# Layer 1's recurrent branch: two decay buffers, a convolution split around the queries' copy, and the second gate's matmuls behind their unit's values

## What was changed

Four edits. (1) `RR` becomes two buffers, used by turns: piece t uses `RR[t % 2]`, and `RR[0]` is the storage of `wpo`. The first tanh of piece t waits for the scan and the squaring of piece t-2 instead of t-1. What used to follow from that wait for `II` is now a wait of its own: the second tanh waits for the multiply of the scan before (`m4`), which reads `II`. (2) As `wpo` is in use until the scan of piece 6, SP loads it only then, behind three weight loads instead of ahead of them. (3) `lru_conv` is issued in two parts, the queries' copy between them. (4) The second gate is issued behind the values of unit 6 instead of ahead of them.

```diff
-        RR = car.take([1024], F32)
+        RR = [wpo, car.take([1024], F32)]
...
                     x_away(3)
-                    norm_w(wpo, 1, 1, "wpo")
                     for i in (LX, L_OUT[1, 0], L_OUT[1, 1]):
                         load(i)
+                    sp.wait_ge(S["hh"], 7)
+                    sp.wait_ge(S["m1r"], 7)
+                    norm_w(wpo, 1, 1, "wpo")
...
                         if u == 4:
                             lru_gate(s + 1, 0)
-                        if u == 6:
-                            lru_gate(s + 1, 1)
                     ca_pv(s, u)
+                    if s < 7 and u == 6:
+                        lru_gate(s + 1, 1)
...
-                if t:
-                    act.wait_ge(S["hh"], t)
-                    act.wait_ge(S["m1r"], t)
-                e.activation(out=RR, in_=two(6 if t == 0 else 0), func=AF.Tanh, scale=0.5, bias=lbah[:, c:c + 1]).then_inc(S["rr"], 1)
+                if t >= 2:
+                    act.wait_ge(S["hh"], t - 1)
+                    act.wait_ge(S["m1r"], t - 1)
+                e.activation(out=RR[t % 2], in_=two(6 if t == 0 else 0), func=AF.Tanh, scale=0.5, bias=lbah[:, c:c + 1]).then_inc(S["rr"], 1)
...
                 act.wait_ge(S["c8"], 1)
+                if t:
+                    act.wait_ge(S["m4"], t)
                 e.activation(out=II, in_=two(6 if t == 0 else 0), func=AF.Tanh, scale=0.5, bias=lbxh[:, c:c + 1]).then_inc(S["ii"], 1)
...
-            def lru_conv(t):
+            def lru_conv(t, part):
                 c, ts = half(t)
+                if part:
+                    dve.wait_ge(S["xc2"], t + 1)
+                    e.scalar_tensor_tensor(out=XC, in0=XH[:, 2:1026], scalar=cw[:, c * 4 + 2:c * 4 + 3], in1=XC,
+                                           op0=ALU.mult, op1=ALU.add).then_inc(S["xc3"], 1)
+                    dve.wait_ge(S["xc3"], t + 1)
+                    e.tensor_copy(out=XCb, in_=XC).then_inc(S["xcb"], 1)
+                    return
...
                 if s < 7:
-                    lru_conv(s + 1)
+                    lru_conv(s + 1, 0)
+                if s < 6:
+                    ca_evac(hp, n0, 0)
+                if s < 7:
+                    lru_conv(s + 1, 1)
                 if s < 6:
                     lru_edge(s + 2)
-                    ca_evac(hp, n0, 0)
                     ca_evac(hp, n0, 1)
```

More of the change, by code:

```diff
@@ L519, in lru_a2 @@
                     pool.wait_ge(S["mg"], t)
-                e.tensor_tensor(out=MM, in0=RR, in1=RR, op=ALU.mult).then_inc(S["m1r"], 1)
+                e.tensor_tensor(out=MM, in0=RR[t % 2], in1=RR[t % 2], op=ALU.mult).then_inc(S["m1r"], 1)
             def lru_mg(t):
@@ L1329, in lru_i @@
                 act.wait_ge(S["c8"], 1)
+                if t:
+                    act.wait_ge(S["m4"], t)
                 e.activation(out=II, in_=two(6 if t == 0 else 0), func=AF.Tanh, scale=0.5, bias=lbxh[:, c:c + 1]).then_inc(S["ii"], 1)
                 act.wait_ge(S["rr"], t + 1)
-                e.activation(out=RR, in_=RR, func=AF.Exp, scale=c8h[:, c:c + 1], bias=c8h[:, c:c + 1]).then_inc(S["aa"], 1)
+                e.activation(out=RR[t % 2], in_=RR[t % 2], func=AF.Exp, scale=c8h[:, c:c + 1], bias=c8h[:, c:c + 1]).then_inc(S["aa"], 1)
             def lru_ln(t):
@@ L1716, in lru_conv @@
                 dve.wait_ge(S["xc0"], t + 1)
-                for jt, sem in enumerate((S["xc1"], S["xc2"], S["xc3"])):
+                for jt, sem in enumerate((S["xc1"], S["xc2"])):
                     e.scalar_tensor_tensor(out=XC, in0=XH[:, jt:jt + 1024], scalar=cw[:, c * 4 + jt:c * 4 + jt + 1], in1=XC,
@@ L1720, in lru_conv @@
                     dve.wait_ge(sem, t + 1)
-                e.tensor_copy(out=XCb, in_=XC).then_inc(S["xcb"], 1)
             def lru_in(t):
@@ L1740, in lru_scan @@
                     dve.wait_ge(S["mg"], t)
-                e.tensor_tensor_scan(out=HH, data0=RR, data1=MM, initial=(0.0 if t % 2 == 0 else hlast), op0=ALU.mult, op1=ALU.add).then_inc(S["hh"], 1)
+                e.tensor_tensor_scan(out=HH, data0=RR[t % 2], data1=MM, initial=(0.0 if t % 2 == 0 else hlast), op0=ALU.mult, op1=ALU.add).then_inc(S["hh"], 1)
             def ca_evac(hp, n, which):
@@ L1766, in ca_norm @@
                 e.tensor_tensor(out=mixT[po, s // 2, cols], in0=stage[s % 2][po, cols], in1=den[po, cols], op=ALU.mult).then_inc(S["cmx"], 1)
-            lru_conv(0)
+            lru_conv(0, 0)
+            lru_conv(0, 1)
             lru_edge(1)
```

## The program it belongs to

```
# C: 64-frame chunks, each query sees its own and 8 earlier chunks
s = einsum('bcqhd,bckhd->bchqk', qc, k_band) * 64 ** -0.5 + bias
o = einsum('bchqk,bckhd->bcqhd', softmax(where(valid, s, min)), v_band)
# D: causal depthwise convolution of width 4, two block-diagonal gates, a scan
xc = conv(x_in, conv_w) + conv_b
r = sigmoid(xb @ w_a + b_a)
i = sigmoid(xb @ w_x + b_x)
log_a = 8 * r * log_sigmoid(lam)
a = exp(log_a)
b = sqrt(-expm1(2 * log_a)) * (i * xc)
h[t] = a[t] * h[t-1] + b[t]
out = h * gelu(gate_in)
```

## Where the time went without the edit

| What | Value |
|---|---|
| Time, median of 3 runs (lowest, highest) | 1817.91 us (1813.39, 1916.59) |
| Profiled execution | 1818.78 us, span of its slowest core 1817.3 us |
| Spans of the eight cores | 1805.0 to 1817.3 us |
| Busy over the span: PE, ACT, DVE | 90%, 48%, 43% |
| Mean granted TensorE clock, slowest core | 0.969 of full |

### One profiled run, no edit

One profiled execution on the slowest core, in us unless ns is written; L12 is line 12 of the kernel. 1 busy time (PEld: TensorE's weight loads), 2 busy tenths in 40 slices (PEclk: granted clock), 3 DMA queues, 4 the chain that ended last, 5 costly groups with the idle time before them and its releaser, 6 DMA issues.

```text
span 1817.3 us, 25196 instructions; the slowest of 8 cores (1805.0 to 1817.3 us)
## 1 busy us (share of the span) xinstructions
PE 1635.0 (90%) x8244; PEld 768.6 (42%) x8408; DVE 789.0 (43%) x1061; ACT 867.9 (48%) x1621; POOL 102.4 (6%) x103
## 2 busy tenths in 40 slices
PE   2888889998899999999999988786799999999998
PEld 1344434443344444444444434343354444444443
DVE  3447774442673052340523255665595233141322
ACT  3545668889683051340523446777795122131321
POOL 0020000000020000000000020101000000000000
PEclk9889989999899999999999999998799999999999
DMA  9989999999996545464455000002324354453532
GB/s 240 130 99 105 136 133 109 111 106 181 158 157 191 153 164 159 153 204 153 158 179 184 24 1 1 1 1 93 98 94 168 142 206 151 162 196 141 209 143 112
DMA packets 81040, 241.14 MB, mean 133 GB/s; under 512 B 7681, under 2 KB 51986, under 8 KB 62482
## 3 DMA queue, kind: packets, MB, share of 16 engines
q1 hardware_dynamic: 32322, 183.59, 30.8%
q0 software_dynamic: 48592, 55.93, 26.6%
HBM read 272.84 MB, written 61.34 MB: 184 GB/s over the span
## 4 chain that ended last, share of the span: by engine, by line
PE 77%; ACT 8%; issue 6%; DVE 5%; DMA 4%; DVEq 0%; ACTq 0%; SPq 0%
PE psum L866 24%; PE psum L835 21%; PE psum L771 3%; PE psum L809 3%; PE psum L674 3%; PE psum L754 3%; PE psum L949 3%; PE psum L710 2%; PE psum L899 2%; DMA x_tm<-x 1%; PE psum L559 1%; PE psum L913 1%; DVE arena L1449 1%; ACT arena L1068 1%; PE psum L996 1%
## 5 line engine op out<-in xcount | busy, mean ns | idle before, releaser
L835 PE MATMUL psum<-hT,wbuf 128*128 128x512 bf16 x2004 | 443.3, 379 | 4.2 <-DVE arena L1627 2.0
L866 PE MATMUL psum<-wbuf,mixT 128*128 128x512 bf16 x2007 | 441.0, 379 | 2.2
L866 PEld LDWEIGHTS psum<-wbuf,mixT 128*128 128x128 bf16 x2048 | 200.2, 98 | 241.8
L835 PEld LDWEIGHTS psum<-hT,wbuf 128*128 128x128 bf16 x2048 | 199.3, 98 | 239.2 <-issue 2.0
L1650 DVE TENSOR_TENSOR mixT<-ftmp 128x512 bf16<-128x512 f32 x256 | 176.1, 691 | 245.9 <-ACT ftmp L1263 245.6
L1263 ACT ACTIVATE ftmp<-psum 128x512 f32<-128x512 f32 x256 | 151.9, 597 | 261.6 <-PE psum L835 259.9
L1209 ACT ACTIVATE arena<-psum,ncum_p 128x512 bf16<-128x512 f32 (+1 forms) x320 | 172.0, 654 | 31.6 <-PE psum L754 13.7
L809 PE MATMUL psum<-wbuf,mixT 128*128 128x512 bf16 x498 | 118.1, 390 | 2.0 <-issue 1.4
L771 PE MATMUL psum<-arena,x_tm 128*128 128x512 bf16 (+3 forms) x303 | 105.3, 348 | 12.6 <-ACT arena L1209 10.1
L1280 ACT ACTIVATE arena<-psum 128x512 bf16<-128x512 f32 x32 | 19.1, 597 | 199.4 <-PE psum L866 199.4
L1635 DVE TENSOR_TENSOR arena<-psum,arena 128x512 f32<-128x512 f32 x32 | 22.1, 691 | 199.3 <-ACT arena L1280 199.3
(11 more groups left out here) (184 smaller groups left out, 1834.5 us busy)
## 6 DMA issues: line engine op xcount, KB each, us to landing
wbuf<-wsb SPq DMA_DIRECT2D x139, 1024.0 KB, 5.8
wsb<-w_up POOLq DMA_DIRECT2D x16, 1024.0 KB, 43.9
wsb<-w_dn POOLq DMA_DIRECT2D x16, 1024.0 KB, 50.7
x_tm<-x SPq DMA_DIRECT2D x28, 512.0 KB, 16.8
xsp<-x_tm SPq DMA_DIRECT2D x15, 512.0 KB, 8.5
x_tm<-xsp SPq DMA_DIRECT2D x15, 512.0 KB, 14.1
wsb<-w_in POOLq DMA_DIRECT2D x7, 1024.0 KB, 37.7
out<-x_tm POOLq DMA_DIRECT2D x12, 512.0 KB, 7.0
```

The costliest lines, as they stand in the source:

```text
L835: ins = e.matmul(banks[(2, 0, 1)[f % 3]][:, :], lhsT=wb(i)[:, c, tok(f % 4)], rhs=hT[:, c, blk(n)], start=(c == 0), stop=(c == 7))
L866: ins = e.matmul(banks[4 + t4][:, :], lhsT=uT[:, f, tok(t4)], rhs=wb(i)[:, f8, :], start=(fg == 0 and f8 == 0), stop=(fg == 3 and f8 == 7))
```

## Expected

A once-a-pass wait for the scan, handed from VectorE to ScalarE to TensorE, set the pace. Savings of 1.2, 15.7 and 3.6 us took 1818.8 to 1798.3; 3.0 for the clock gave 1801 us (1797 to 1805, chance 0.60).

## On the chip

New time over old: 0.9892, so faster.

| | before | changed |
|---|---|---|
| Time, median of 4 runs on one chip (lowest, highest) | 1816.36 us (1813.39, 1916.59) | 1796.07 us (1794.94, 2054.58) |
| Ratio, 95% interval | | 0.9892 [0.9878, 0.9905] |
| Profiled execution, span of its slowest core | 1818.78 us, 1817.3 us | 1796.24 us, 1794.7 us |
| Mean granted clock, slowest core | 0.969 | 0.977 |

What follows compares the result with a forecast made beforehand.

Steps and rivals of the forecast that it cites:

- The wait and its removal: ScalarE's first tanh waits for the scan once a pass; two buffers let table load and tanh start 3.1 us earlier.
- Piece one: End of unit 5's exponentials to second tanh in each pass: forecast 4.7 us instead of 6.87.
- piece three: End of the receive of the next-but-one convolution input to the end of the next pass's unit 5: 9.28 us.
- piece two: Second tanh to end of the receive of the next-but-one convolution input, with ScalarE the bound: 13.02 us.
- The clock's term: TensorE falls to 1.2 GHz in half of the seven passes and pays 0.85 us each: 3.0 us.
- What a low clock costs later in the pass is mostly hidden: Only in the second pass did ScalarE wait for TensorE at the receive, 1.34 us; the third showed no idle time there.
- The rule on table switches: A drain of about 1.38 us beside each table load; seven loads losing idle cover give back 9.7 us: 1811.
- (a): Rival: TensorE's clock falls in every pass and stays low long, 13 us given back, 1811 us; chance 0.13.
- (b): Rival: the clock never falls and the first period is shorter still, 1794 to 1798 us; below 1797, chance 0.10.
- (c): Rival: a ScalarE table switch costs more behind work, seven times a fraction of 1.4 us, up to 1811; chance 0.04.
- (d): Rival: a late first gate or the multiply holds the second tanh, piece one 6 to 7 us, 1815 to 1819; chance 0.10.
- (e): Rival: slower, as shorter gaps leave TensorE at 1.2 GHz through most of a pass, some 1840 us; chance 0.03.

Runs made afterwards that it cites:

- filler: Unit 7's score matmuls issued eleven times over in the kernel before, five times in the changed one, in the first seven passes: 1811.26 and 1795.25 us.
- buffers-only kernel: The changed kernel with second gate and convolution put back, leaving two decay buffers, the second tanh's wait and the later weight row load: 1788.15 us, ratio 0.9841.
- unsplit kernel: The changed kernel with the convolution again in one piece ahead of the queries' copy: 1795.19 us, ratio 0.9888.

## Looking back

### Why the prediction came out as it did

**The wait and its removal: right.** Both waits went, and the load stands behind unit 5's exponentials or the first gate. Piece one was summed at 4.7 us and is 4.80 (4.83 in the fourth pass); piece three 9.28 and 9.28 (1145.56 to 1154.84). TensorE's gap, put at 2.3 us, is 1.94.

**The number: 5 us too high, and most of that is where the sum started.** 1796.07 us lies just under the 1797 to 1805 of the forecast and in the part given 0.10. I started from the profiled execution, 1818.8 us, whose slowest core came to the loop late (5.4 us later than the changed kernel's); three of the four runs of the kernel before took 1813.39 to 1817.91.

**The sum of the periods: within 2 us, by errors that offset.** Five periods were forecast at 135.0 us and took 133.8 (1079.63 to 1213.45): piece two was put at 13.0 throughout and is 12.6 in every other pass (1159.67 to the receive's end at 1172.26). The last period was forecast at 25.0 and took 26.6, the first pass saves 0.4 us (5.50 us from unit 5 to the second tanh, before 5.89) and not 1.2. Both of these are the clock, for which the forecast had a term of its own: with filler the last period is 24.9, and on cores whose clock stayed up the first pass saves 1.2 (31.35 against 32.57). Together this core saved 0.4 + 16.9 + 2.0 = 19.3 us between those marks, where 20.5 - 3.0 = 17.5 were forecast.

**The clock's term: right in size, wrong in where.** I charged half of seven passes with 0.85 us, 3.0 in all. On the slowest core the low level hit the gate in two passes, each time 1.68 us of idle ahead of the second tanh in place of 0.84, and once, at 1227.5, the way from the receive to the seventh pass's gate: 0.84 + (26.62 - 24.89) = 2.6 us.

**"What a low clock costs later in the pass is mostly hidden": wrong.** I named one pass in which ScalarE waits at the receive. Of the second to the sixth pass four show it, one of them the sixth, whose row stood in my own with 1.39 us; with filler none does. The two that were not shown, in the kernel before:

```profile
1188.61 1.02 ACT L1314 ACTIVATE arena<-psum 128x1024 f32<-128x1024 f32 x1 [0.59 <-PE psum L913]
...
1218.70 1.02 ACT L1314 ACTIVATE arena<-psum 128x1024 f32<-128x1024 f32 x1 [0.79 <-PE psum L913]
```

With the two of 1.34 and 1.39 us that is 4.1 us of waits, and the filler gave 6.15 in the stretch. The sum did not suffer, since it took the measured periods of before (30.1, low clock included) and not the 29.2 of the third pass; but a quarter of the gain was the clock, and the prediction put all of it on the wait.

**The gate behind the values: the sign right, the size a little low.** 0.8 us a pass forecast, 0.95 measured at full clock (piece one of the third pass 4.80 against 3.71, or 3.83 with the split kept), and with it the clock's 1.7 to 2.75 us, of which the kernels with the gate ahead pay 0.3 or less. As I read it, that is because there the gate cuts TensorE's gap in two; this is not shown, as no run tried it alone. The buffers-only kernel, TensorE:

```profile
1130.09 0.59 PE L931 MATMUL psum<-arena 128*128 128x512 bf16 x2 [1.10 <-ACT arena L1325]
1131.01 0.60 PE L998 MATMUL psum<-arena,x_tm 128*128 128x128 bf16 x4 [0.32 <-ACT arena L1354]
```

**The split: costed at nothing, and it is a small loss**, up to 0.2 us a pass by the rows and 0.6 us in the changed kernel's stretch at full clock (194.0 against 193.4). It is not true that the gap between dependent operations can be filled at best: the copy itself waits for the accumulation ahead, 0.17 us, because that wait was left ahead of it. **The load**: nothing, as said, though it moved behind three weight loads and not two.

**The rule on table switches.** All seven loads of L1325 in the changed kernel's passes stand behind work, with 0.02 to 0.18 us between. A drain of 1.38 us, as the Trainium skill (ScalarE: Activation LUTs, "What ACT_TABLE_LOAD costs") counts beside each load, is not in the rows, and the 1811 by that rule did not come; what does agree is the load's 1.28 us.

**The rivals.** (a) Not here, though the unsplit kernel falls in five passes of seven and still pays only 2.75 us. (b) The time is in its range, 1796.07, but its condition, a clock that never falls, did not hold. (c) No, by the paragraph above. (d) The first gate did become the last to arrive in four of the seven passes, which moved the load by 0.15 to 0.18 us. (e) Nothing of it: on the slowest core, up to the seventh pass's second tanh, the clock is low for 10 us of the loop, where it was 37.

### What to carry to other kernels

A buffer that a late reader on one engine holds against an early writer on another can stop a third; look for it where one engine's wait is another's a step later, and double the buffer before moving anything else. Then price each companion edit by itself: here two buffers bring 27 us of the stretch, 6 of them by the clock, and the gate moved with them gives back 7. What another engine waits for goes ahead of what only fills the queue.

### What the runs showed of the hardware

- **Repeated, useless matmuls made the loop shorter.** In the kernel before, ten more rounds of unit 7's scores in TensorE's idle time took 6.15 us off the 214.65 us of the loop stretch, and the second gate's pair behind the stall took 0.59 us instead of 1.01. The kernel with them, TensorE:

```profile
1139.99 0.59 PE L929 MATMUL psum<-arena 128*128 128x512 bf16 x2 [0.66 <-ACT arena L1323]
```

- **Gaps of 1.94 and 2.01 us at the same place had different outcomes**, pass after pass. In the one the granted clock stayed at 1.00, in the other it was 0.56 over the next 3.4 us. The length alone does not decide it: in the changed kernel's first pass two cores have the same gap of 2.25 us, here TensorE and the stretch behind it, core 1 and then core 5:

```profile
1074.40 0.60 PE L998 MATMUL psum<-arena,x_tm 128*128 128x128 bf16 x4 [2.25 <-ACT arena L1354]
1074.40:1077.80 3.40, 2.61 (x16) 1.45 (x17) 0.99 (x1) 2.56 (x4) 1.23 (x1) 1.00 0.00 0
```

```profile
1075.99 1.01 PE L998 MATMUL psum<-arena,x_tm 128*128 128x128 bf16 x4 [2.25 <-ACT arena L1354]
1076.00:1079.40 3.40, 3.21 (x12) 1.50 (x13) 0.17 (x1) 1.73 (x3) 1.22 (x1) 0.54 0.00 0
```

  The granted clock is 1.00 behind the one and 0.54 behind the other. What else decides was not tried.
